# Mixer and cross attention in three rounded passes over four banks; the latent gate product split around the up-projections

## Chip, cores and metric

One core of one Trainium2 chip. The metric is device microseconds from the start to the end of the program; the figure of a kernel is the median of its runs. All inputs and the output are float32.

## The reference

A block on 256 tokens of width 1024, followed by a two-layer block over 256 context and 256 own tokens. Only the parts near the change are given.

```python
# first block, once; h = rms_norm(x), m = rms_norm(mem)
proj = h @ w_in                                  # 1024 -> 7 parts of 512
cb, cc, cx, hq, hf, hi, hg = split(proj, 7)      # parts 0 to 6
y_a = cb * causal_conv(cc * cx, conv_w)          # 3 taps
o = hgrn2_chunkwise(hq, (1 - lb) * sigmoid(-hf), hi, log(lb + (1 - lb) * sigmoid(hf)))
y_b = rms(o) * hgrn_norm * silu(hg)
x = x + concat(y_a, y_b) @ w_out                 # mixout
q, (k, v) = rms_norm(x) @ w_q, split(m @ w_kv)   # xq, xk, xv
x = x + softmax(q k^T / 16) v @ w_o              # 4 heads of 256; xo
x = x + moe(rms_norm(x))                         # 16 experts, top 2 of one group
# second block, two layers: three branches (neighbourhood, latent, differential)
# of attention; each branch's output is multiplied by silu(z), z = h @ w_z (512 wide).
# latent branch: ckv = h @ w (288), cq = h @ w (384), normed, then up-projected
# to q (768) and to k, v (1024)
```

## The kernel before

Five engine programs are written out by hand. Each engine runs its own program in order and they meet at semaphores. SyncE issues every load (`load_program`, line 206), TensorE multiplies (`tensor_program`, 345), ScalarE evacuates banks and evaluates functions (`scalar_program`, 970; all its activations show as L978), VectorE does norms, masks, maxima and sums (`vector_program`, 1382), GpSimd powers, rotations and some products (`gpsimd_program`, 2159).

Weights come in chunks of 1024 x 512 (2 MB) through a ring of four slots of `pool6` in the first block and of three later. `weight_chunks` (102) lists them in order with the step that frees each one's slot; SyncE issues chunk n once chunk n - 4 is used. In the two layers the chunks are halves of 512 rows (1 MB), keys "s0" and "s1".

PSUM has eight banks: G0, G1 for products, T0, T1 for transposes, S0, S1 for scores, O0, O1 for values. `use` (353) makes TensorE wait for the last reader of a bank.

A product in the first block is plain float32. `gemm_t` (450, records on L458) makes the transposed result: for each of two banks ("pair") and each of two blocks of 128 outputs, eight matmuls of 256 columns. `gemm_rows` (440, records on L446) makes rows: for each of two tiles of 128 tokens, eight matmuls of 512 columns. A float32 matmul leaves two records. In the two layers `gemm_split` (392) and `split_tile` (380, L387 to L389) use three rounded passes: weights and activations are each the sum of a rounded high part and the rest, and high x high, high x low and low x high are accumulated. ScalarE copies the high part of a half chunk (`high_parts`, 1174), and VectorE (L1956) or GpSimd (L2210) subtracts it to get the low part (`low_parts`), in place. `split_bank` (376) walks over G0, G1, O0, O1.

Order of the first block on TensorE: mix 4, mix 3 (transposed), mix 5 (rows); then four iterations, for parts 6, 1, 2, 0: `conditioning` (489, L496, a product for the second block's tables), in the first one also the turns of the memory tiles, `level_scores` (523, L541) of two of the eight levels, `turn_conditioning`, the product of the part. Level n goes through VectorE (`level_diff`, L1541 and L1545), ScalarE (exp), GpSimd (L2190, L2191), TensorE, and back to VectorE, which takes the scores (`take_scores`, 1548, L1553 and L1560) and so frees the banks S0 and S1. Then the hgrn output, mixout 0 and 1 (the second one's banks wait for `add_part`, L1629), xk 0 and 1, xv 0 and 1, the turns of the cross tiles, xq 0 and 1, eight units of attention (L610, L469, L626), the turns of the context tiles (ScalarE's `h_part` reads them), xo 0 and 1, the turns for the router, the router and the experts.

Order of the latent branch on TensorE: ckv, cq, z, the turns of the normed latents (VectorE reads them, L1978), up-projection uq, then per tile the turn of q heads and ukv, the turns of the key heads, attention (L820 and after). Key heads of own tokens are rotated by GpSimd (L2267) before they are turned. ScalarE reads z's banks with silu in `gate`, right after cq.

Of the kernel before, what the change touches and what calls it, by code (L numbers as in the profile page):

```python
# [13 lines left out]
F32 = mybir.dt.float32  # L14
F32R = mybir.dt.float32r
U32 = mybir.dt.uint32
ALU = mybir.AluOpType
# [84 lines left out]
def weight_chunks(w):  # L102
# [7 lines left out]
    for part in [4, 3, 5]:  # L110
        before.append((("mix", part), cols(w["w_in"][0], 512 * part, 512), ("mix", part, 1)))
    for n, part in enumerate([6, 1, 2, 0]):
        before.append((("ada", 0, n), cols(w["w_ada_2"][0], 512 * n, 512), ("ada", 0, n)))
        before.append((("mix", part), cols(w["w_in"][0], 512 * part, 512), ("mix", part, 1)))
    for half in range(2):
        before.append((("mixout", half), cols(w["w_out"][0], 512 * half, 512), ("mixout", half, TT - 1)))
    for n in range(2):
        before.append((("xk", n), cols(w["w_kv"][0], 512 * n, 512), ("xk", n, 1)))
    for n in range(2):
        before.append((("xv", n), cols(w["w_kv"][0], D + 512 * n, 512), ("xv", n, TT - 1)))  # L120
    for n in range(2):
        before.append((("xq", n), cols(w["w_q"][0], 512 * n, 512), ("xq", n, 1)))
    for n in range(2):
        before.append((("xo", n), cols(w["w_o"][0], 512 * n, 512), ("xo", n, TT - 1)))
# [81 lines left out]
def load_program(sp, k):  # L206
# [51 lines left out]
    for slot in range(MOE_RING):  # L258
        if slot < RING:
            held = [n for n in range(len(before)) if n % RING == slot][-1]  # L260
            sp.wait_ge(k.gemm_done.sem, k.gemm_done.at(*before[held][2]))
        else:
            sp.wait_ge(k.scores_done.sem, k.scores_done.at("x", TT - 1, HEADS1 - 1))
# [81 lines left out]
def tensor_program(pe, k):  # L345
# [18 lines left out]
    def split_weights(key, cols):  # L364

        if key[0] in ("na", "diff") and key[2:] in (("v", "s1"), ("q", "s0"), ("q", "s1")) or key[0] == "z" and key[2] != 1:
# [46 lines left out]

    def gemm_first(l, key):
# [25 lines left out]
    def gemm_rows(key, kt, cols, lhs, groups, out_cols=None):  # L440

        wt = weights(key, kt, cols)
        for step, tile, c0, n, reader in groups:
            bank = gemm_bank(*reader)
# [44 lines left out]
    def conditioning(l, n):  # L489
# [3 lines left out]
        bank = k.bank_of["ada", l, n] = gemm_bank(k.ada_rows_ready, l, n)  # L493
# [13 lines left out]
    mh = lambda c: k.ht[:, c, 0:TOK]  # L507
# [15 lines left out]
    def level_scores(n):  # L523
# [21 lines left out]
    gemm_t(("mix", 3), xh, (k.mix_read, 3))  # L545
    gemm_rows(("mix", 5), KT_D, 512, lambda c, t: tile_of_h(c, 2 + t),
              [(("mix", 5, t), t, 0, 512, (k.mix_read, 5, t)) for t in range(TT)])
    wait(k.silu_c)
    for n, part in enumerate([6, 1, 2, 0]):
# [7 lines left out]
        gemm_t(("mix", part), xh, (k.mix_read, part) if part not in (2, 0) else (k.conv_read, part))  # L557
# [2129 lines left out]
```

## Time and profile before

| | |
|---|---|
| median of 3 runs | 1866.45 us (1865.3 to 1867.78) |
| profiled execution, its own time | 1864.14 us |
| its span, first to last instruction | 1862.3 us |
| TensorE, VectorE, ScalarE, GpSimd busy | 1712.0, 764.2, 552.2, 503.5 us |
| mean granted TensorE clock | 0.976 |
| first block up to the experts' first product | 0 to about 354 us |
| experts | 354 to about 600 us |
| latent up-projections of layers 1 and 2 | from 888 and from 1561 us |

The page lists busy time and its share, 40 slices of the span, DMA queues, the chain that ended last, and groups of instructions. In a row of the timeline the numbers are the start and the length in microseconds; in brackets stands how long the engine was idle before and who released it. PE is TensorE, DVE VectorE, ACT ScalarE, POOL GpSimd.

### The profile page before, as it was taken

The page shows a single profiled execution, that of the slowest core. Times are in us where ns is not written, and L with a number is a line of the kernel's source. Part 1 is how long each engine was busy: PE and PEld are TensorE (multiplying, and loading weights), DVE is VectorE, ACT ScalarE, POOL GpSimd, SP SyncE. Part 2 cuts the span into 40 slices and gives each one's busy share as a digit, 9 for nine tenths or more (in the row PEclk, how much of TensorE's full clock was granted, in tenths as well). Part 3 has the DMA queues.
Part 4 walks back from the last instruction along what each step waited for, and adds up shares of the span by engine and source line. Part 5 has one row for each costly group of instructions (what it writes and reads, how often), then busy time and mean ns, then how long its engine had stood idle before and what let it go on. Part 6 is the DMA issues. An engine that isn't in the chain of part 4 may idle for free.

```text
span 1862.3 us, 21430 instructions
## 1 busy us (share of the span) xinstructions
PE 1712.0 (92%) x8338; PEld 1235.1 (66%) x8338; DVE 764.2 (41%) x1483; ACT 552.2 (30%) x991; POOL 503.5 (27%) x288
## 2 busy tenths in 40 slices
PE   7999988799998999999899999889989998899898
PEld 6686674534343786789567887568767685588676
DVE  3443022321212755502555332563576604454453
ACT  1310012010102226412364133551233622443452
POOL 0220000000002332023450254132334334626534
PEclk9999999799999999999999999999999998899999
DMA  8653310899997240013201224621324132032622
GB/s 305 220 210 136 135 46 30 335 415 393 412 393 306 74 135 24 24 43 111 68 1 68 68 90 158 226 69 46 122 85 149 46 118 95 23 122 93 215 80 91
DMA packets 90429, 269.14 MB, mean 145 GB/s; under 512 B 5344, under 2 KB 9696, under 8 KB 83680
## 3 DMA queue, kind: packets, MB, share of 16 engines
q1 hardware_dynamic: 90336, 267.85, 39.2%
q8 instruction: 64, 1.05, 0.2%
q14 instruction: 29, 0.24, 0.0%
HBM read 266.79 MB, written 1.05 MB: 144 GB/s over the span
## 4 chain that ended last, share of the span: by engine, by line
PE 80%; DVE 9%; ACT 4%; POOL 3%; issue 3%; DMA 1%; POOLq 0%; DVEq 0%; SPq 0%; ACTq 0%
PE bank L387 10%; PE bank L389 10%; PE bank L388 10%; PE bank L458 8%; PE bank L446 7%; PE bank L702 6%; PE bank L469 6%; PE bank L851 5%; PE bank L722 3%; PE bank L677 2%; PE bank L932 2%; PE bank L934 2%; PE bank L933 2%; PE bank L733 2%; PE bank L820 2%
## 5 line engine op out<-in xcount | busy, mean ns | idle before, releaser
L387 PE MATMUL bank<-split_ring,h_hi 128*128 128x512 f32 (+2 forms) x896 | 345.4, 385 | 18.5 <-POOL split_ring L2210 8.3
L388 PE MATMUL bank<-split_ring,h_hi 128*128 128x512 f32 (+2 forms) x896 | 343.0, 383 | 0.0
L389 PE MATMUL bank<-split_ring,h_lo 128*128 128x512 f32 (+2 forms) x896 | 342.9, 383 | 0.0
L2210 POOL TENSOR_TENSOR split_ring<-weights_qt_kt,split_ring 128x2048 fp32r<-128x2048 f32 (+2 forms) x38 | 163.4, 4302 | 464.0 <-ACT split_ring L978 445.1
L387 PEld LDWEIGHTS bank<-split_ring,h_hi 128*128 128x128 f32 x896 | 169.9, 190 | 51.9 <-issue 6.1
L389 PEld LDWEIGHTS bank<-split_ring,h_lo 128*128 128x128 f32 x896 | 170.0, 190 | 31.7
L388 PEld LDWEIGHTS bank<-split_ring,h_hi 128*128 128x128 f32 x896 | 170.2, 190 | 30.6
L2177 POOL TENSOR_TENSOR small<-small 128x1 f32<-128x1 f32 (+3 forms) x53 | 55.3, 1043 | 361.6 <-DVE small L1399 178.7
L458 PE MATMUL bank<-ht,weights_qt_kt 128*128 128x256 f32 x640 | 141.2, 383 | 1.6 <-DVE ht L1430 1.6
L469 PE MATMUL bank<-const,probs 128*128 128x128 f32 x608 | 104.7, 293 | 41.2 <-ACT probs L978 22.0
L469 PEld LDWEIGHTS bank<-const,probs 128*128 128x128 f32 x608 | 68.7, 145 | 110.0 <-ACT probs L978 78.5
L851 PE MATMUL bank<-v,probs 128*128 128x128 f32 x960 | 140.5, 287 | 0.0
L978 ACT ACTIVATE split_ring<-weights_qt_kt 128x2048 fp32r<-128x2048 f32 (+2 forms) x58 | 106.2, 1832 | 107.9 <-DMA weights_qt_kt<-in_w_in 87.5
L458 PEld LDWEIGHTS bank<-ht,weights_qt_kt 128*128 128x128 f32 x640 | 122.4, 192 | 19.4 <-DVE ht L1430 2.3
L978 ACT ACTIVATE head_rows<-bank 128x512 f32<-128x512 f32 (+2 forms) x92 | 47.3, 526 | 263.5 <-PE bank L389 84.2
L851 PEld LDWEIGHTS bank<-v,probs 128*128 128x128 f32 x960 | 119.9, 194 | 6.4 <-ACT probs L978 0.2
L2022 DVE TENSOR_REDUCE small<-bank 128x1 f32<-128x512 f32 (+1 forms) x144 | 86.4, 601 | 78.3 <-PE bank L833 44.9
L702 PE MATMUL bank<-weights_qt_kt,head_rows 128*64 128x512 f32 x512 | 111.6, 594 | 0.6 <-DVE head_rows L1789 0.6
L978 ACT ACTIVATE probs<-bank,small,q_rstd 128x512 f32<-128x512 f32 (+1 forms) x96 | 67.7, 706 | 67.3 <-DVE small L2027 66.7
L978 ACT ACTIVATE aux<-bank 128x512 f32<-128x512 f32 (+1 forms) x56 | 31.8, 567 | 187.6 <-PE bank L389 185.9
L702 PEld LDWEIGHTS bank<-weights_qt_kt,head_rows 128*64 128x64 f32 x512 | 36.1, 137 | 70.5 <-issue 69.7
L2324 POOL TENSOR_TENSOR split_ring<-weights_qt_kt,split_ring 128x2048 fp32r<-128x2048 f32 x18 | 82.2, 4567 | 1.4
(262 smaller groups left out, 2446.6 us busy)
## 6 DMA issues: line engine op xcount, KB each, us to landing
weights_qt_kt<-in_w_in SPq DMA_DIRECT2D x60, 1024.0 KB, 5.1
weights_qt_kt<-in_w_gate_flat SPq DMA_DIRECT2D x16, 2048.0 KB, 10.4
weights_qt_kt<-in_w_up_flat SPq DMA_DIRECT2D x16, 2048.0 KB, 14.4
weights_qt_kt<-in_w_down_flat SPq DMA_DIRECT2D x16, 2048.0 KB, 13.1
weights_qt_kt<-in_w_ada SPq DMA_DIRECT2D x12, 2048.0 KB, 8.0
weights_qt_kt<-in_w_in SPq DMA_DIRECT2D x7, 2048.0 KB, 10.5
weights_qt_kt<-in_w_br SPq DMA_DIRECT2D x12, 1024.0 KB, 7.5
weights_qt_kt<-in_w_kv SPq DMA_DIRECT2D x4, 2048.0 KB, 8.0
```

Source lines behind the costliest of these rows:

```text
L387: nc.tensor.matmul(out, h_hi, w_hi[:, c, :], start=(kt == 0), stop=False)
L388: nc.tensor.matmul(out, h_hi, w_lo[:, c, :], start=False, stop=False)
L389: mm = nc.tensor.matmul(out, h_lo, w_hi[:, c, :], start=False, stop=(kt == KT_D - 1))
L446: mm = nc.tensor.matmul(bank[:, 0:n], lhs(c, tile), wt[:, c, c0:c0 + n], start=(c == 0), stop=(c == kt - 1))
L458: mm = nc.tensor.matmul(bank[:, 256 * g:256 * g + 256], wt[:, c, P * f:P * f + P], rhs(c), start=(c == 0), stop=(c == KT_D - 1))
L469: mm = nc.tensor.transpose(bank[0:width, P * n:P * n + P], block, k.ident)
L702: mm = nc.tensor.matmul(bank[CAP * j:CAP * j + CAP, :], k.tokens[:, c, CAP * j:CAP * j + CAP], wts[j][:, c, :], start=(c == 0), stop=(c == ...
L851: mm = nc.tensor.matmul(bank[:, 0:P], k.probs_t[:, n % 2, P * c:P * c + P], k.v[:, c, vc:vc + P], start=(c == 0), stop=(c == last))
L978: return nc.scalar.activation(out, in_, func, **more)
L2022: ins = v.tensor_reduce(nmax, bank[:, 0:keys], X_AXIS, ALU.max, negate=True)
L2210: g.tensor_tensor(k.split_ring[:, slot, 0:n], k.pool6[:, slot * SLOT:slot * SLOT + n], k.split_ring[:, slot, HALF:HALF + n].bitcast(F32), ...
L2324: g.tensor_tensor(k.split_ring[:, slot, 0:HALF], k.pool6[:, slot * SLOT:slot * SLOT + HALF], k.split_ring[:, slot, HALF:SLOT].bitcast(F32) ...
```

## The change

In the first block, fourteen of seventeen projections (mix 3, 5, 6, 1, 2, 0, xk, xv, xq, xo) take three rounded passes; mix 4 and mixout stay float32. Their weights are loaded as 28 halves, each into a slot of the same ring of four. ScalarE makes each high part (`half_high`) and VectorE each low part (`half_low`); both calls are placed one by one between what these engines did before. The activations are split too: `mixer_hi/lo`, `mem_hi/lo`, `x_hi/lo`, `t_hi/lo` (the attention output, of which VectorE subtracts the low part per unit). The products use `split_bank`, so four banks, where they used two. The logarithm of f moves ahead of the copies of mix 3 on ScalarE. The turns of the cross tiles move between xv 0 and xv 1. On VectorE, ht_out of the cross tiles moves behind the context norm and the lambda dots. The first expert loads are issued slot by slot from the end of the cross scores on.

In the latent branch the first half of z stays before the turns of the latents; its four (layer 2: two) banks are held, the second half comes after the up-projections and before the turns of the key heads. The up-projections use S0 and S1, and ScalarE's `gate` moves behind the evacuation of ukv.

```diff
+    def add_halves(name, n, of, c0):
+        src = cols(of, c0, 512)
+        before.append(((name, n, "s0"), src[:, 0:KT_S, :], ("first", name, n)))
+        before.append(((name, n, "s1"), src[:, KT_S:KT_D, :], (name, n, 1)))
...
+    def gemm_t_split(key, rhs, reader):
+        banks = [split_bank(*reader, pair) for pair in range(2)]
+        for part in range(2):
+            w_hi, w_lo = split_weights((*key, "s%d" % part), 512)
+            for pair in range(2):
+                k.bank_of[(*key, pair)] = banks[pair]
+                for g in range(2):
+                    out = banks[pair][:, TOK * g:TOK * g + TOK]
+                    f = slice(P * (2 * pair + g), P * (2 * pair + g) + P)
+                    for c in range(KT_S):
+                        kt = KT_S * part + c
+                        h_hi, h_lo = (side(kt) for side in rhs)
+                        nc.tensor.matmul(out, w_hi[:, c, f], h_hi, start=(kt == 0 and g == 0), stop=False, skip_group_check=True)
+                        nc.tensor.matmul(out, w_hi[:, c, f], h_lo, start=False, stop=False, skip_group_check=True)
+                        mm = nc.tensor.matmul(out, w_lo[:, c, f], h_hi, start=False, stop=(kt == KT_D - 1), skip_group_check=True)
...
-        gemm_t(("mix", part), xh, (k.mix_read, part) if part not in (2, 0) else (k.conv_read, part))
+        gemm_t_split(("mix", part), (rows_hi, rows_lo), (k.mix_read, part) if part not in (2, 0) else (k.conv_read, part))
...
+    wait(k.mem_split)
+    mem = (k.mem_hi, k.mem_lo)
     for n in range(2):
-        gemm_t(("xk", n), mh, (k.cross_read, "xk", n))
+        gemm_t_split(("xk", n), (lambda kt: k.mem_hi[:, kt, :], lambda kt: k.mem_lo[:, kt, :]), (k.cross_read, "xk", n))
     for n in range(2):
-        gemm_rows(("xv", n), KT_D, 512, tile_of_h,
-                  [(("xv", n, t), t, 0, 512, (k.cross_read, "xv", n, t)) for t in range(TT)])
-    for t in range(TT):
-        turn_normed("cross", t)
+        gemm_split(("xv", n), 512, [(("xv", n, t), t, (k.cross_read, "xv", n, t)) for t in range(TT)], lhs=mem)
+        if n == 0:
+            for t in range(TT):
+                turn_normed("cross", t)
...
@@ tensor_program, latent branch
-                gate_product()
+                z_banks = {}
+                gate_half(0, z_banks)
...
                 for t in late:
                     turn_heads("mla", "q", t)
                     keys_values(t)
+                gate_half(1, z_banks)
                 for t in early + late:
                     turn_heads("mla", "k", t)
...
@@ vector_program, mixer
         ht_out("mem", t, P * t, col("mem_norm", 0, 8))
+    half_low(("mix", 6, "s0"))
     for n in range(0, len(LEVELS), 2):
+        half_low(("mix", (6, 1, 2, 0)[n // 2], "s1"))
         take_scores(n)
         take_scores(n + 1)
...
         if n == 4:
             conv_products()
+        if n < 6:
+            half_low(("mix", (1, 2, 0)[n // 2], "s0"))
...
@@ vector_program, cross attention
+    half_low(("xk", 0, "s0"), ("xk", 0, "s1"))
+    wait(k.mem_high)
+    v.tensor_tensor(k.mem_lo, k.ht[:, :, 0:TOK], k.mem_hi.bitcast(F32), ALU.subtract).then_inc(k.mem_split.sem, k.mem_split.step())
     add_to_x("mixout")
+    half_low(("xk", 1, "s0"))
     for t in range(TT):
         norm("cross", t, k.x_rows[:, t, :])
-    for t in range(TT):
-        ht_out("cross", t, TOK + P * t, col("xattn_norm", 0, 8))
+    half_low(("xk", 1, "s1"), ("xv", 0, "s0"), ("xv", 0, "s1"))
...
@@ scalar_program, after the attention units
+    half_high(("xo", 1, "s1"))
```

## Rows read from the trace of the kernel before

**Rows 1.** The page: TensorE busy first, then the granted clock in 40 slices.
```profile
PE 1712.0 (92%) x8338; PEld 1235.1 (66%) x8338; DVE 764.2 (41%) x1483; ACT 552.2 (30%) x991; POOL 503.5 (27%) x288
...
PEclk9999999799999999999999999999999998899999
```

**Rows 2.** The page: the chain that ended last, shares by engine.
```profile
PE 80%; DVE 9%; ACT 4%; POOL 3%; issue 3%; DMA 1%; POOLq 0%; DVEq 0%; SPq 0%; ACTq 0%
```

**Rows 3.** TensorE's timeline: xk and xv; start, length, line, shapes, records.
```profile
178.32 27.79 PE L458 MATMUL bank<-ht,weights_qt_kt 128*128 128x256 f32 x128
205.95 27.63 PE L446 MATMUL bank<-weights_qt_kt,ht 128*128 128x512 f32 x64
```

**Rows 4.** Stretches: length, busy us and records of each engine, granted clock, DMA.
```profile
604.17:614.62 10.45, 10.45 (x48) 8.65 (x47) 8.57 (x14) 0.60 (x1) 1.41 (x2) 1.00 0.17 70
...
620.80:625.50 4.70, 4.70 (x12) 3.64 (x11) 4.49 (x4) 0.18 (x1) 3.19 (x1) 0.50 0.00 0
925.00:930.00 5.00, 2.41 (x11) 1.94 (x12) 1.56 (x2) 1.13 (x2) 4.84 (x6) 0.63 0.15 58
```

**Rows 5.** TensorE's timeline: rounded passes of 288 columns.
```profile
832.23 0.29 PE L388 MATMUL bank<-split_ring,h_hi 128*128 128x288 f32 x1
...
833.83 0.29 PE L388 MATMUL bank<-split_ring,h_hi 128*128 128x288 f32 x1
```

**Rows 6.** Groups by form: count, busy us, mean ns, idle before.
```profile
L978 ACT ACTIVATE split_ring<-weights_qt_kt 128x2048 fp32r<-128x2048 f32 x50 | 95.6, 1913 | 100.8 <-DMA weights_qt_kt<-in_w_in 80.4 <-DMA weights_qt_kt<-in_w_out 20.3
```
```profile
L2078 DVE TENSOR_TENSOR y_hi<-weights_qt_kt,y_hi 128x2048 fp32r<-128x2048 f32 x6 | 13.7, 2288 | 0.9 <-ACT y_hi L978 0.8
```

**Rows 7.** DMA issues: count, KB each, us to landing.
```profile
weights_qt_kt<-in_w_in SPq DMA_DIRECT2D x60, 1024.0 KB, 5.1
```

**Rows 8.** Timeline: two mixer iterations, then y ready and mixout 1.
```profile
70.11 13.98 PE L458 MATMUL bank<-ht,weights_qt_kt 128*128 128x256 f32 x64
...
84.02 1.92 PE L496 MATMUL bank<-weights_qt_kt,sc 128*32 128x512 f32 x16
...
87.07 0.73 DVE L1560 COPY_PREDICATED y<-aux,bank 128x512 f32<-128x512 uint32 x1 [11.48 <-PE bank L541]
...
90.25 13.98 PE L458 MATMUL bank<-ht,weights_qt_kt 128*128 128x256 f32 x64
...
157.92 1.12 DVE L1621 SCALAR_TENSOR_TENSOR aux<-bank,cols,head_rows 128x128 f32<-128x128 f32 x4 [2.75 <-PE bank L469]
...
164.59 13.90 PE L446 MATMUL bank<-weights_qt_kt,aux 128*128 128x512 f32 x32
```

**Rows 9.** Timeline: context norm to lambda dots; turns before and after xo.
```profile
236.83 1.22 DVE L1648 CUSTOM_DVE_ANT_0 v<-ctx_rows 128x1024 f32<-128x1024 f32 x1
...
243.81 0.23 DVE L1476 TENSOR_SCALAR rowv<-rowv 128x128 f32<-128x128 f32 x1
...
291.34 0.63 PE L469 MATMUL bank<-const,v 128*128 128x128 f32 x4 [1.31 <-ACT o L978]
...
325.07 1.59 PE L469 MATMUL bank<-const,probs 128*128 128x128 f32 x8 [3.29 <-DVE probs L1415]
```

**Rows 10.** Timeline: latent branch of layer 1, then two rows of layer 2.
```profile
862.40 4.69 DVE L1971 TENSOR_SCALAR o<-o,small 128x256 f32<-128x256 f32 x1 [0.66 <-POOL small L2177]
...
883.84 0.75 DVE L1978 TENSOR_TENSOR weights_qt_kt<-bank,cols 128x256 f32<-128x256 f32 x2 [9.28 <-PE bank L469]
...
917.71 3.60 PE L446 MATMUL bank<-weights_qt_kt 128*128 128x512 f32 x8
...
927.57 5.72 PE L469 MATMUL bank<-const,head_rows 128*96 128x128 f32 x24 [4.05 <-POOL head_rows L2267]
...
934.07 1.13 PE L820 MATMUL bank<-weights_qt_kt 96*128 96x256 f32 x4 [0.77 <-ACT weights_qt_kt L978]
...
1557.55 0.76 DVE L1978 TENSOR_TENSOR weights_qt_kt<-bank,cols 128x256 f32<-128x256 f32 x2 [3.86 <-PE bank L469]
...
1600.71 3.78 PE L820 MATMUL bank<-weights_qt_kt 96*128 96x512 f32 x4 [0.77 <-ACT weights_qt_kt L978]
```

More of the change, by code:

```diff
@@ L364, in split_weights @@
     def split_weights(key, cols):
-        if key[0] in ("na", "diff") and key[2:] in (("v", "s1"), ("q", "s0"), ("q", "s1")) or key[0] == "z" and key[2] != 1:
+        if key[0] in ("mix", "xk", "xv", "xq", "xo") or key[0] in ("na", "diff") and key[2:] in (("v", "s1"), ("q", "s0"), ("q", "s1")) or key[0] == "z" and key[2] != 1:
             wait(k.weights_split_dve, *key)
@@ L898, in tensor_program @@
                           [(("mla", l, "uq", t, half), t, 384 * half, 384, (k.proj_read, "mla", l, "uq", t, half))
-                           for t in late for half in range(2)])
+                           for t in late for half in range(2)], pick=latent_bank)
                 for t in early:
@@ L986, in scalar_program, with half_high @@
     activate(k.lb, k.lb_raw, ACT.Sigmoid).then_inc(k.lb_ready.sem, k.lb_ready.step())
+    def half_high(*keys):
+        for key in keys:
+            slot, value = k.landed[key]
+            act.wait_ge(k.slot_loaded[slot], value)
+            activate(k.split_ring[:, slot, HALF:SLOT], k.pool6[:, slot * SLOT:slot * SLOT + HALF], ACT.Copy)\
+                .then_inc(k.weights_high.sem, k.weights_high.step(*key))
+    wait(k.ht_ready, "mixer", TT - 1, 1)
+    for part in range(2):
+        ins = activate(k.mixer_hi[part], k.ht[:, KT_S * part:KT_S * part + KT_S, TOK:2 * TOK], ACT.Copy)
+    ins.then_inc(k.mixer_high.sem, k.mixer_high.step())
+    half_high(("mix", 3, "s0"), ("mix", 3, "s1"))
     for pair in range(2):
@@ L994, in scalar_program @@
         activate(k.kk[:, at], bank, ACT.Sigmoid, scale=-1.0).then_inc(k.mix_read.sem, k.mix_read.step(4, pair))
+        if pair == 0:
+            half_high(("mix", 5, "s0"))
+    wait(k.f_ready)
+    activate(k.lf, k.lf, ACT.Ln).then_inc(k.logf_ready.sem, k.logf_ready.step())
+    half_high(("mix", 5, "s1"))
     for pair in range(2):
@@ L1510, in vector_program, with half_low @@
         ht_out("mixer", t, TOK + P * t, col("mix_norm", 0, 8))
+    def half_low(*keys):
+        for key in keys:
+            slot, _ = k.landed[key]
+            wait(k.weights_high, *key)
+            v.tensor_tensor(k.split_ring[:, slot, 0:HALF], k.pool6[:, slot * SLOT:slot * SLOT + HALF],
+                            k.split_ring[:, slot, HALF:SLOT].bitcast(F32), ALU.subtract)\
+                .then_inc(k.weights_split_dve.sem, k.weights_split_dve.step(*key))
+    wait(k.mixer_high)
+    for part in range(2):
+        ins = v.tensor_tensor(k.mixer_lo[part], k.ht[:, KT_S * part:KT_S * part + KT_S, TOK:2 * TOK],
+                              k.mixer_hi[part].bitcast(F32), ALU.subtract)
+    ins.then_inc(k.mixer_split.sem, k.mixer_split.step())
+    half_low(("mix", 3, "s0"))
     dve.wait_ge(k.mem_loaded, 16)
-    for t in range(TT):
-        norm("mem", t, k.ctx_rows[:, t, :])
+    norm("mem", 0, k.ctx_rows[:, 0, :])
+    half_low(("mix", 3, "s1"))
+    norm("mem", 1, k.ctx_rows[:, 1, :])
     for pair in range(2):
```

178 lines of the change are left out of this document (132 added, 46 removed).

## Prediction

> **What bounds the kernel now.** I read the page first, for the share of each engine and the clock in 40 slices [rows 1], then the chain that ended last [rows 2], then TensorE's timeline stage by stage, and last what sits between its products. TensorE is busy 92% of the span and 80% of the chain is its own work; the clock is full almost everywhere. So a product's time is paid in full, and a microsecond off a product comes back unless TensorE then waits for someone. In the mixer and cross attention the products are float32: the two transposed ones of xk (64 matmuls of 256 columns, each recorded in two halves) fill 27.79 us, the two row products of xv (32 matmuls of 512 columns) 27.63 [rows 3]. Layers 1 and 2 already use the three-pass form. The two stages to change have idle ScalarE, VectorE and DMA (VectorE 41%, ScalarE 30% overall), which is what hides the splitting.
>
> **Part 1, the products alone.** A float32 matmul of 256 columns takes 27.79/64 = 434 ns, one of 512 takes 27.63/32 = 863 ns [rows 3]. Rounded passes of 512 columns follow each other by 10.45/46 = 227 ns [rows 4] (48 records, one begun before the stretch), those of 288 columns by (833.83 - 832.23)/12 = 133.3 ns [rows 5] (first and last of 13). The line through both is 107 ns per 256 columns plus 13. The new transposed products use 256 columns, a shape of which there is no row. Its bounds: not below 106.7 ns (256 columns at 2.4 GHz, the slope of the rows), not above 133.3 ns if a fixed cost such as the weight load takes over. I take 120, by the line, since it is nearest to 288 columns.
> Transposed product: before 32 x 434 = 13.9 us, after 96 x 0.120 = 11.5: 2.4 less, nine of them (mix 3, 6, 1, 2, 0, xk, xq): 21. Rows product: before 16 x 863 = 13.8, after 48 x 0.227 = 10.9: 2.9 less, five of them (mix 5, xv, xo): 14.5. Together **35.5 us** if nobody waits; with 133.3 ns it is 24, with 106.7 ns 47.
> The Trainium skill, TensorE: Matmul & The Clock Gate, Back-to-back issue gap, puts a warm matmul at N/2.4 + 2.5 ns; that is an estimate of 109.2 ns at 256 columns, with which the sum would be 864 x 10.8 ns = 9.3 us larger. At 288 columns it says 122.5 where the row has 133.3, so I don't use it.
>
> **Part 2, who feeds them.** Each of 28 half chunks needs a 1 MB load (5.1 us to landing [rows 7]), a ScalarE copy (1.9) and a VectorE subtraction (2.3) [rows 6]: 9.3 us after its slot is free, plus queueing. TensorE takes 5.5 to 5.8 us per half and the ring has four, so 17 us pass before the slot must be ready. In total ScalarE gets 54 us and VectorE 64 us more, plus the activations' own splits; the ring itself isn't late. What is late is the order on the queues, since both engines run in program order:
> (a) *First mixer iteration.* VectorE now has the two lows of mix 6 between the mem tiles' ht_out and take_scores(0). Level 1's scores wait for that copy's bank. Before, mix 6 began at 70.11 [rows 8]. mix 3 and mix 5 end 5.3 us sooner (2.4 + 2.9), but the two lows (4.6 us) stand before the copy: **4.7 us** are given back, mix 6 begins at 69.5. Both halves' highs are ready by then (slots freed 45.6 and 51.1, plus 5.1 and 1.9 and ScalarE's queue, 59).
> (b) *The three others.* The low of the current product's second half stands ahead of take_scores(2n). Its slot frees only when the first half of the product before is read: 5.8 us before that product's end, so landing is 0.7 us before the end; ScalarE first reads the product's last bank (0.6 + 0.2), then copies (1.9), VectorE subtracts (2.3): ready 5.1 us after the product's end. Before, conditioning began at 84.02 and the taking copy at 87.07, 3.05 us later; from there to the product at 90.25 it took 3.2 [rows 8]. So each product starts 2.05 us later after its predecessor's end; the last 2.5, as it waits for conv_products' second half and two lows: **6.6** for three. Mixer: 5 x 2.4 + 2.9 = 14.9, minus 4.7 and 6.6: 3.6 us ahead at mix 0's end.
> (c) *mixout.* After y is ready (157.92 + 1.12 [rows 8], now 155.4) VectorE does two lows and mem_lo (6.9 us) before it adds the first half to x (0.7): 163.0. mixout 1, which reuses that bank, could start at 164.59 - 3.6 = 161.0 [rows 8]: **2.0** lost.
> (d) *xv.* The turns of cross now stand between the two xv products and wait for ht_out, which VectorE reaches only after the context norm and lambda dots (236.83 to 244.04, 7.2 us [rows 9]), an exp on ScalarE, about 1 us of small scalings and two lows (4.6). VectorE is through with xv 0's last low at 198.2 (slot free 188.9, plus 5.1, 1.9, 2.3) and so arrives at 211.4, with xv 0 ending at 211.3. The turns then cost about what they cost before: nothing taken, bounds -0.7 and 2. xk and xq run dense.
> (e) *Before xo.* ScalarE copies the last half (1.9) ahead of the first h_part: **1.9**, and 0.5 for the half in front of the first exp. The attention units themselves keep their pace: the new 0.43 us subtraction on VectorE sits in the 2 us in which TensorE does a turn, values and scores.
> (f) *After xo.* Because both tiles are now accumulated over two halves, the last tile overlaps the first tile's norm by 2.7 us and not 6.9. The second tile's turn came after 3.29 us of idle [rows 9], now 4.2: **0.9**. The expert loads start earlier, which saves nothing: routing hides them already.
> Sum: 35.5 - 4.7 - 6.6 - 2.0 - 2.4 - 0.9 = 18.9.
> (g) *Clock.* The idle 4.6 us of (a) is as long as those after which the granted clock read 0.63 [rows 4, 10], and dense work after another gap ran at 0.50 for 4.7 us [rows 4]: about **2.6** lost behind (a), between 0 and 2.6 at each of the gaps of 3 us in (d) and (e), of which I take none in the sum. That leaves **16.3** for the front part.
>
> **Part 3, the latent gate.** In layer 1, TensorE stands 4.05 us before the key heads' turns, for GpSimd's rotation, and attention starts at 934.07 [rows 10]. Half of z (10.9 us, 48 passes) moves behind the up-projections, so everything that feeds that rotation starts sooner. How much: VectorE's first latent operation was at 883.84 after 9.28 idle, so it can move by 9.3 and not 10.9 [rows 10]. The up-projections ended at 917.71 + 3.60 [rows 10], so the z half ends at 921.3 - 9.3 + 10.9 = 922.9. ScalarE then has its last silu (0.8) and eight head copies of 0.7, so attention starts at 929.3: **4.8**. In layer 2 half of z is 5.5 us; VectorE had 3.86 idle and attention started at 1600.71 [rows 10], with the same waits ahead; all of it moves by 3.86, and the turns behind it run warm (0.6): **4.5**. Both attentions now start warmer than 0.63 [rows 4]: 0.7 and 1.5, bounds 0 and 4. The up-projections use the score banks, free there. The loads behind z's second slot come 30 us later and are used after attention. Total **11.5**, bounds 7 and 15.
> VectorE is free that late because a 0.35 us scaling took 4.69 beside GpSimd's subtraction [rows 10]. The Trainium skill, SBUF — State Buffer, SBUF: two separate sides, says GpSimd and VectorE share a port pair that is locked for a whole instruction; the trace agrees.
>
> **Sum.** 16.3 + 11.5 = 27.8; I take off 1.3 for small waits not listed: 26.5. The profiled execution is 1864.14 us (span 1862.3, 1.8 us around it), so 1837.6 there. The median shown is 2.3 us above that execution: 1866.45 - 26.5 = **1840 us**.
>
> **Rivals.** *R1, gaps cost less:* the clock stays full in (a), the attentions start fully warm, passes come nearer 115 ns (4.3 us more): 1831 to 1835. For it: the engine holds full clock over idles of 1.3 us [rows 9]. *R2, the queues cost more:* cold clock at (d), (e) and mixout too (7.8), and lows that run beside GpSimd's level products. Those lows take whole instructions longer: as the 4.69 us row shows, one may stand behind a 1.3 to 2 us product, three times 1.4 beyond the cover that the wait for the second half gives, 4.2 us. Alone that gives 1844, with the clock 1852. The Trainium skill, SBUF — State Buffer, SBUF: two separate sides, states that lock as a rule. *R3, the latent split gives nothing*, because z's second half replaces the wait, as it would if GpSimd's chain didn't move: 11.5 less, 1851. Against it: VectorE was idle before its first latent operation. *R4, slower:* the 256-column pass. It has half the columns per weight load. If a pass cost 150 ns, 864 of them would eat 26 of the gain; if it cost the same as 512 columns (226.7), they'd add 92 us: 1932. For it only that the shape has no row; against it that 288 columns already cost 133.3. *R5:* the products stay float32 or the gate unsplit; the diff shows the opposite.
>
> **Chances.** Main case (1835 to 1845) 0.60, R1 0.15, R2 0.16, R3 0.04, R4 0.05. I leave out R4 and the end of R2: 1831 to 1850. The measurement can tell about 0.2%, 3.7 us, from no change: faster 0.92, same 0.03 (R2 and R3 together), slower 0.05.
>
> **What would show it.** Right: 256-column passes 120 ns apart; mix 6 starting near 69.5 with 4.6 us idle before level 1's scores; xq ending near 249; latent attention of layer 1 starting 4.8 us less after cq than before. Wrong: passes above 133 ns, waits on slots' loads inside a product, or the key heads still waiting for GpSimd.

## The result, and the profile after

The kernel after takes 1844.96 us (median of 4 runs, 1843.04 to 1845.54), the kernel before 1866.67 on the same chip: a ratio of 0.9882 with a 95% interval of 0.9865 to 0.9899, 21.7 us less. The forecast was 1840, 26.5 less. A second set of runs gave 1843.20 and 0.9870 (0.9854 to 0.9886), so the shortfall is 3 to 5 us. In the profiled execution (1845.52 us, span 1843.7) the gain is 18.6 us.

The page of the kernel after: span, busy time, the granted clock. It answers to [rows 1].

```profile
span 1843.7 us, 22259 instructions
...
PE 1686.4 (91%) x8706; PEld 1251.6 (68%) x8706; DVE 838.0 (45%) x1523; ACT 608.3 (33%) x1023; POOL 504.5 (27%) x288
...
PEclk9999997899999999999999999999999998899999
```

TensorE is busy for 25.6 us less (1712.0 to 1686.4), but the span is only 18.6 shorter: 7 us came back as waits. ScalarE has 56 and VectorE 74 us more to do (54 and 64 forecast, plus the activations' own splits).

TensorE's timeline after. Start, length, engine and line, shapes, records; in brackets the idle time ahead and who ended it. Two early passes of mix 3 and its last, then the first mixer iteration (level 1's scores, mix 6) and the second (conditioning, the second level's scores).

```profile
35.23 0.28 PE L430 MATMUL bank<-mixer_hi,split_ring 128*128 128x256 f32 x1
35.35 0.28 PE L431 MATMUL bank<-mixer_lo,split_ring 128*128 128x256 f32 x1
...
46.27 0.28 PE L432 MATMUL bank<-mixer_hi,split_ring 128*128 128x256 f32 x1
...
67.87 3.76 PE L568 MATMUL bank<-weights_qt_kt 128*128 128x128 f32 x16 [5.05 <-DVE y L1674]
...
71.91 0.36 PE L430 MATMUL bank<-mixer_hi,split_ring 128*128 128x256 f32 x1
...
83.58 1.92 PE L524 MATMUL bank<-weights_qt_kt,sc 128*32 128x512 f32 x16
...
89.19 2.02 PE L568 MATMUL bank<-weights_qt_kt 128*128 128x128 f32 x16 [1.70 <-DVE y L1681]
```

The rounded passes of 256 columns follow each other by 0.12 us: 92 steps from 35.23 to 46.27. That was the term with no row before, taken as 120 ns. A transposed product now takes 11.67 us (71.91 to 83.58) where it took 13.9 [rows 8]. The price stands beside it: 5.05 us of idle ahead of level 1's scores, and then 16 matmuls in 3.76 us that take 2.02 in the next iteration. 1.70 us of idle come in each of the next two, 2.07 in the fourth.

VectorE in the same stretch: low parts (L1619) ahead of the copies of the level scores (L1674, L1681), two in the first iteration, the second half's in the next.

```profile
62.65 4.48 DVE L1619 TENSOR_TENSOR split_ring<-weights_qt_kt,split_ring 128x2048 fp32r<-128x2048 f32 x2
67.05 0.68 DVE L1674 COPY y<-bank 128x512 f32<-128x512 f32 x1
...
86.12 2.29 DVE L1619 TENSOR_TENSOR split_ring<-weights_qt_kt,split_ring 128x2048 fp32r<-128x2048 f32 x1 [1.74 <-ACT split_ring L1034]
88.33 1.48 DVE L1681 COPY_PREDICATED y<-aux,bank 128x512 f32<-128x512 uint32 x2
```

The waits around mixout and xo, after. They answer to [rows 8] (mixout 1) and [rows 9] (the turns ahead of xo and after it).

```profile
166.01 2.38 PE L474 MATMUL bank<-weights_qt_kt,aux 128*128 128x512 f32 x5 [1.64 <-DVE x_rows L1754]
...
278.75 0.63 PE L497 MATMUL bank<-const,v 128*128 128x128 f32 x4 [2.88 <-ACT o L1034]
...
281.53 0.63 PE L390 MATMUL bank<-split_ring,t_hi 128*128 128x512 f32 x1
...
309.06 1.97 PE L497 MATMUL bank<-const,probs 128*128 128x128 f32 x8 [2.94 <-DVE probs L1518]
```

The second turn after xo comes at 309.06 and not 325.07: the front part is 16.0 us ahead (16.4 in the second execution), against a forecast of 16.3.

The latent branches, after: TensorE in layer 1 and in layer 2. They answer to [rows 10].

```profile
861.15 0.74 PE L497 MATMUL bank<-const,o 128*128 128x128 f32 x4 [2.00 <-DVE weights_qt_kt L2125]
...
865.47 18.17 PE L474 MATMUL bank<-weights_qt_kt,aux 128*128 128x384 f32 x48 [0.65 <-DVE aux L2125]
...
918.06 1.13 PE L863 MATMUL bank<-weights_qt_kt 96*128 96x256 f32 x4 [0.84 <-ACT weights_qt_kt L1034]
...
1538.85 1.09 PE L497 MATMUL bank<-const,o 128*128 128x128 f32 x4 [6.59 <-DVE weights_qt_kt L2125]
...
1579.80 1.44 PE L497 MATMUL bank<-const,head_rows 128*96 128x128 f32 x8 [2.65 <-POOL head_rows L2414]
1582.02 1.22 PE L863 MATMUL bank<-weights_qt_kt 96*128 96x512 f32 x1 [0.77 <-ACT weights_qt_kt L1034]
```

The 4.05 us of idle ahead of layer 1's key heads [rows 10] are gone. But two new waits stand ahead of the latents' turns, 2.00 and 6.59 us, both for VectorE. VectorE and GpSimd beside them, layer 1:

```profile
848.38 4.69 DVE L2118 TENSOR_SCALAR o<-o,small 128x256 f32<-128x256 f32 x1 [0.66 <-POOL small L2324]
...
860.58 0.76 DVE L2125 TENSOR_TENSOR weights_qt_kt<-bank,cols 128x256 f32<-128x256 f32 x2
...
848.31 4.61 POOL L2357 TENSOR_TENSOR split_ring<-weights_qt_kt,split_ring 128x2048 fp32r<-128x2048 f32 x1
```

VectorE's first latent operation (L2125) no longer waits: its chain of norms is now what TensorE waits for. In that chain an operation that takes 0.35 us elsewhere takes 4.69, beside GpSimd's low part of the gate's second half of weights.

The granted clock in the stretches behind these waits (length, busy us and records of each engine, clock, DMA): the mixer's first iteration, the up-projection of layer 1, that of layer 2.

```profile
57.00:72.00 15.00, 9.51 (x64) 7.24 (x63) 8.57 (x9) 2.99 (x3) 1.93 (x2) 0.77 0.59 211
...
865.50:883.50 18.00, 18.00 (x49) 10.38 (x50) 6.25 (x9) 3.43 (x7) 6.43 (x12) 0.86 0.00 0
...
1542.00:1559.00 17.00, 16.72 (x41) 8.65 (x42) 6.86 (x10) 3.94 (x10) 6.54 (x12) 0.88 0.00 1
```

Of its two levels, 1.2 and 2.4 GHz, the clock was at the lower one for part of each ("cold" from here on): 0.86 is 28% of the stretch.

### The profile page after: what moved, and what is told of

Read it like the earlier page. It is cut to its first block, busy times and chain, and to the rows that moved or that the text cites. A ratio compares the mean times of both kernels' runs of the same rounds, so it can differ in the third digit from the quotient of the medians.

```text
span 1843.7 us, 22259 instructions
## 1 busy us (share of the span) xinstructions
PE 1686.4 (91%) x8706; PEld 1251.6 (68%) x8706; DVE 838.0 (45%) x1523; ACT 608.3 (33%) x1023; POOL 504.5 (27%) x288
## 4 chain that ended last, share of the span: by engine, by line
PE 79%; DVE 10%; ACT 4%; issue 3%; POOL 2%; DMA 1%; POOLq 0%; DVEq 0%; SPq 0%; ACTq 0%
PE bank L389 11%; PE bank L391 11%; PE bank L390 11%; PE bank L745 6%; PE bank L497 6%; PE bank L894 5%; PE bank L474 3%; PE bank L765 3%; PE bank L430 2%; PE bank L431 2%; PE bank L432 2%; PE bank L988 2%; PE bank L990 2%; PE bank L989 2%; PE bank L720 2%
## 5 line engine op out<-in xcount | busy, mean ns | idle before, releaser
L1034 ACT ACTIVATE split_ring<-weights_qt_kt 128x2048 fp32r<-128x2048 f32 (+2 forms) x86 | 159.5, 1857 | 175.3 <-DMA weights_qt_kt<-in_w_in 102.4
L1034 ACT ACTIVATE aux<-bank 128x512 f32<-128x512 f32 x48 | 28.7, 598 | 185.4 <-PE bank L391 185.4
L1034 ACT ACTIVATE probs<-bank 128x512 f32<-128x512 f32 (+1 forms) x152 | 77.6, 510 | 13.4 <-PE bank L497 13.4
L1619 DVE TENSOR_TENSOR split_ring<-weights_qt_kt,split_ring 128x2048 fp32r<-128x2048 f32 x28 | 64.9, 2333 | 34.2 <-ACT split_ring L1034 34.1
```

Source lines behind the costliest of these rows:

```text
L1034: return nc.scalar.activation(out, in_, func, **more)
L1619: v.tensor_tensor(k.split_ring[:, slot, 0:HALF], k.pool6[:, slot * SLOT:slot * SLOT + HALF], k.split_ring[:, slot, HALF:SLOT].bitcast(F32) ...
```

## The experiments

All times are medians. The ratio is to the kernel before on the same chip; intervals are 95%. To compare versions inside the latent branch, one figure is read from each trace: from the last pass of the query latent's product (384 columns) to the first attention score.

| | layer 1 | layer 2 | ratio to before | us |
|---|---|---|---|---|
| before | 72.7 | 64.7 | 1 | 1866.7 |
| after | 70.6 | 61.4 | 0.9882 (0.9865 to 0.9899) | 1844.96 |
| after, second set | 70.4 | 61.4 | 0.9870 (0.9854 to 0.9886) | 1843.20 |
| gate split alone | 70.3 | 61.3 | 0.9960 (0.9948 to 0.9972) | 1857.74 |
| after, gate whole | 72.3 | 63.8 | 0.9900 (0.9886 to 0.9915) | 1847.08 |
| after, gate tile ahead | 66.2 | 60.2 | 0.9856 (0.9843 to 0.9868) | 1838.32 |
| after, low part behind | 70.3 | 61.4 | 0.9875 (0.9859 to 0.9890) | 1843.61 |
| after, low part clear | 66.2 | 56.9 | 0.9826 (0.9813 to 0.9840) | 1834.14 |

**The second set.** The first trace of after takes 260.6 us from layer 1's first product (587.0) to the latent gate (847.6).

> The kernel after once more, unchanged, as the yardstick for the edits below and for two readings of its trace. Reading 1: the 2.2 us that its first trace lost between the first product of layer 1 and the latent gate (260.6 us where four other kernels took 257.7 to 258.4) were chance; here 258.4. Reading 2: they belong to the change: 260 again. Either way TensorE stands 2.0 us ahead of the latents' turns in layer 1 and the up-projection takes 17.3 to 18.0 us, and 6.6 in layer 2. Time 1845.

It took 258.3; in all the other traces the stretch is 257.7 to 259.4. So the 2.2 us came with that one execution, and no part of the change is blamed for them. That the profiled gain (18.6) is under the medians' (21.7) has mostly another source: before's profiled execution, 1864.14, lies 2.5 us under its median of 1866.67, and after's only 0.6 above its own.

**The gate split alone, and the gate whole.** Part 3 by itself on the kernel before, and taken out of the kernel after. The second edit is shown without the banks and ScalarE's `gate`, which go back with it; the first is its reverse on the kernel before:

```diff
-                z_banks = {}
-                gate_half(0, z_banks)
+                gate_product()
...
-                gate_half(1, z_banks)
```

> The kernel before with the latent gate split alone (projections stay float32). Theory A, from the trace of after: VectorE's latent operations move up by 9.3 us in layer 1 and 3.8 in layer 2, as forecast, but the shorter cover leaves TensorE idle for 2.0 and 6.6 us ahead of the latents' turns, and in layer 1 the up-projection behind runs cold (18.2 instead of 15.75 us). Part 3 is then worth 3.4 + 3.2 = 6.6 us: 1860.1, with those idles in the trace. Theory B: Part 3 gives its 11.5 us and the shortfall arose in other stages: 1855.2. Theory C: it gives nothing by itself: 1866.7.

> The kernel after with the latent gate whole again, ahead of the up-projections, and its banks as before. Theory A: 6.6 us more than after, 1851.6, no idle over 0.5 us ahead of the latents' turns, and 4 us idle ahead of the key heads' turns again. Theory B: 11.5 us more, 1856.5. Theory C: 1845.

Alone it gives 0.4% (0.28 to 0.52), 5.2 to 9.7 us. By the traces it shortens the way to attention by 2.4 us in layer 1 and 3.4 in layer 2 (table), and in its trace too the up-projection of layer 1 runs cold (17.3 us, against 15.6 with the gate whole). TensorE stands 2.09 and 8.17 us ahead of the latents' turns, where theory A had 2.0 and 6.6. So the worth is theory A's: its 6.6 lies in the interval, 11.5 outside it, and so does nothing at all. Taken out of after, it costs 2.1 to 3.9 us by the medians, where A expected 6.6 and B 11.5; by the traces the gate whole is 1.7 to 1.9 us behind the two of after in layer 1 and 2.4 in layer 2, some 4.2 together. B is out. The edit's worth beside the other parts, 4 us, is smaller than alone by less than the intervals can separate. With the gate whole, TensorE stands 1.15 and 4.05 us ahead of the key heads again, as before.

**A gate tile ahead.** One of four tiles of the second half (in layer 2 one of two) before the turns:

```diff
                 gate_half(0, z_banks)
+                gate_half(1, z_banks, tiles_of(l, "q")[:1])
...
-                gate_half(1, z_banks)
+                gate_half(1, z_banks, tiles_of(l, "q")[1:])
```

> The kernel after with one token tile of the gate's second half (12 passes, 2.7 us) ahead of the up-projections as well; the other tiles stay behind. Theory A (the new idle of 2.0 us ahead of the turns in layer 1 cools the clock, and that costs 2.4 us in the up-projection): the idle goes, the up-projection starts 0.7 later and ends 1.7 earlier, less is left of the gate behind it, attention of layer 1 starts 4.4 us earlier; layer 2 unchanged, since 3.8 of its 6.6 us idle stay: 1840.5. Rival: the clock is low there whatever TensorE did, or GpSimd's rotation sets attention's start: 1843.3 to 1845.7.

TensorE in this kernel, layer 1, and its clock in the up-projections of both layers:

```profile
860.49 0.74 PE L497 MATMUL bank<-const,o 128*128 128x128 f32 x4 [0.46 <-DVE weights_qt_kt L2126]
...
864.40 15.75 PE L474 MATMUL bank<-weights_qt_kt,aux 128*128 128x384 f32 x48 [0.65 <-DVE aux L2126]
```

```profile
864.00:880.00 16.00, 15.60 (x49) 9.18 (x50) 6.60 (x10) 3.44 (x7) 6.43 (x12) 1.00 0.00 1
1537.00:1552.00 15.00, 15.00 (x44) 7.93 (x45) 6.96 (x10) 4.17 (x11) 6.54 (x12) 1.00 0.00 0
```

With 2.7 us more of work in front, the 2.00 us of idle become 0.46, the clock is 1.00, and the same 48 matmuls take 15.75 us and not 18.17. Attention comes 4.4 and 4.1 us sooner than in the two traces of after; 4.4 was expected. Layer 2 gave 1.2 where nothing was expected: there too the up-projection is warm now (14.7 us, where after took 16.7). The time is 1838.3, 5 to 7 us under after, for 4.4 expected. The wait thus cost 1.5 us by itself and 2.4 in the clock of the products behind it; a later trace, below, shows that this second part is not the same in every execution.

**GpSimd's low part behind the norms, and clear of them.** The first kernel moves one subtraction of GpSimd behind the last latent norm; the second makes it wait until VectorE has also taken the turned latents.

```diff
                         power(1, "latent", l, part, t)
-                    if part == "ckv":
-                        low_parts(("z", l, b, "s1"))
+                low_parts(("z", l, b, "s1"))
```

```diff
                         power(1, "latent", l, part, t)
+                wait(k.latent_turned, l, "cq", tiles_of(l, "q")[-1])
                 low_parts(("z", l, b, "s1"))
```

> The kernel after, with GpSimd's low part of the gate's second half of weights (4.6 us, in the trace of after at 848.3 and 1529.8, between the norms' small operations of the latents) moved behind the last latent norm; with the gate split, its product runs over 30 us later. Theory A: that low part holds up VectorE's 0.35-us operation beside it for 4.7 us, and the whole chain of latent norms behind it by 4.3 us; the whole gate hid this before the change, half of it does not. Without it the idle of 2.0 us ahead of the turns in layer 1 goes, with the 2.4 us of cold clock in the up-projection (4.4 us), and in layer 2 the idle falls from 6.6 to 2.3, with 0 to 1.5 us of clock (4.3 to 5.8): 9 to 10 us less than after, 1834. The 4.7-us row becomes 0.35. Rival 1: VectorE's long operation has another cause, no change: 1844. Rival 2: the low part now collides with the rotation or arrives late for the gate's second half, half of the gain: 1839.

The first kernel, VectorE and GpSimd, layer 1:

```profile
853.80 4.72 DVE L2118 TENSOR_SCALAR v<-v,small 128x384 f32<-128x384 f32 x1 [0.66 <-POOL small L2324]
...
853.73 4.57 POOL L2357 TENSOR_TENSOR split_ring<-weights_qt_kt,split_ring 128x2048 fp32r<-128x2048 f32 x1
```

No gain, 1843.6: the expectation failed, though not its mechanism. GpSimd came free for the low part exactly where VectorE began its last scaling, 0.07 us later, and that one took 4.72 us in place of the earlier one. All others in the chain take 0.42. That the two meet is no accident: each scaling waits for a power of GpSimd's (`POOL small`), and GpSimd's next instruction in the queue is then the low part. The Trainium skill, SBUF — State Buffer, SBUF: two separate sides, says that GpSimd and a VectorE instruction in a two-port mode or with two SBUF inputs contend for one port pair, and that whichever starts first has it for its whole instruction. The trace agrees: GpSimd starts 0.07 us ahead, and the scaling ends 0.22 us behind it.

> The run with the low part behind the latent norms changed nothing, because that low part then started 0.07 us ahead of VectorE's last latent operation, which took 4.72 us in its turn. Here GpSimd first waits until VectorE has taken the last turned latent; then nothing of the chain is left to hold up. Theory A (an operation of VectorE that begins beside GpSimd's 4.6-us low part stands until it ends, and that stretches the chain ahead of the up-projection): the 4.7-us row goes, in layer 1 the idle of 2.0 us and 2.0 to 2.4 us of cold clock with it, attention of layer 1 starts 4 us earlier; in layer 2 the idle of 5.6 to 6.6 falls to 1.3 to 2.3 and up to 2 us of clock follow: 8 to 10 us less than after, 1834 to 1836. Rival: the low part beside the up-projection holds up VectorE's query squares or GpSimd's rotation, and through them the key heads: 1839 to 1842.

The second kernel: VectorE and GpSimd in layer 1, then TensorE in layer 1 and 2.

```profile
855.41 0.42 DVE L2118 TENSOR_SCALAR v<-v,small 128x384 f32<-128x384 f32 x1 [0.66 <-POOL small L2324]
...
863.23 4.50 POOL L2357 TENSOR_TENSOR split_ring<-weights_qt_kt,split_ring 128x2048 fp32r<-128x2048 f32 x1 [7.85 <-DVE aux L2125]
...
859.30 0.74 PE L497 MATMUL bank<-const,o 128*128 128x128 f32 x4 [0.46 <-DVE weights_qt_kt L2125]
...
1529.20 0.74 PE L497 MATMUL bank<-const,o 128*128 128x128 f32 x4 [2.30 <-DVE weights_qt_kt L2125]
```

Now the 4.7 us are gone. Ahead of the turns stand 0.46 and 2.30 us of idle in place of 2.00 and 6.59, and attention starts 4.2 and 4.5 us sooner than in after. The time is 1834.1, 9 to 11 us less, as theory A had it. The kernel with the gate whole has the same stall, but there 10.9 us more of gate product cover it. Against that kernel the way to attention is now 6.1 and 6.9 us shorter, 13 together, where Part 3 had promised 9.3 up to that point and 11.5 with the clock behind it: the split brings that much, but only once this stall is out of the way.

**The scores' copies first.** Steps (a) and (b): VectorE's low parts go behind the copies, the second half's between the two exponent differences.

```diff
-    half_low(("mix", 6, "s0"))
     for n in range(0, len(LEVELS), 2):
-        half_low(("mix", (6, 1, 2, 0)[n // 2], "s1"))
         take_scores(n)
+        if n == 0:
+            half_low(("mix", 6, "s0"))
         take_scores(n + 1)
         if n + 2 < len(LEVELS):
             level_diff(n + 2)
+        half_low(("mix", (6, 1, 2, 0)[n // 2], "s1"))
+        if n + 2 < len(LEVELS):
             level_diff(n + 3)
```

> The kernel after with VectorE's order in the four mixer iterations changed: the low parts that stand ahead of the level scores' copies go behind the copies (first iteration: both; the others: the second half's), between copies and the exponents' differences. Theory A (the idles of 5.05, 1.70, 2.07 and 0.88 us ahead of the second level's scores come from those low parts alone, as in steps (a) and (b) of the forecast, and the cold clock behind the first one): 4.2 + 1.2 + 1.6 + 0.4 and 1.7 of clock less, 1836. Rival: ScalarE's high parts or GpSimd's level products set the pace there, and the waits only change places: 1843 to 1845. A second rival: a low part arrives late inside the product (wait on the second half's weights), 2 us in an iteration: 1845 to 1850.

TensorE in this kernel: first iteration, second iteration, mixout 1.

```profile
63.78 2.02 PE L568 MATMUL bank<-weights_qt_kt 128*128 128x128 f32 x16 [0.88 <-DVE y L1674]
...
66.00 0.36 PE L430 MATMUL bank<-mixer_hi,split_ring 128*128 128x256 f32 x1
...
77.67 1.92 PE L524 MATMUL bank<-weights_qt_kt,sc 128*32 128x512 f32 x16
79.53 4.11 PE L568 MATMUL bank<-weights_qt_kt 128*128 128x128 f32 x32
...
153.12 1.10 PE L474 MATMUL bank<-weights_qt_kt,aux 128*128 128x512 f32 x2 [1.64 <-DVE x_rows L1756]
```

The idle ahead of level 1's scores falls from 5.05 to 0.88 us, those scores take 2.02 us and not 3.76, and in the other iterations both levels run without a gap (the 32 matmuls from 79.53). From product to product it is now 17.83 us (66.00 to 83.83), in after 19.50. Mixout 1 begins at 153.12, 12.9 us before after's 166.01 and 11.2 before the second execution's 164.29. The time is 1832.2, a ratio of 0.9817 (0.9804 to 0.9830), 11 to 13 us less, where 9 were expected; the expectation had counted 2.8 of the three idles of 1.70, 1.70 and 2.07 us, and all of them went. Both rivals are out: the wait didn't change places, and no product waits for a late low part.

**xo's last high part later, mixout's first half first.** Steps (e) and (c):

```diff
-    half_high(("xo", 1, "s1"))
     wait(k.ada_ready, 0)
     for t in range(TT):
         for half in range(2):
             h_part(0, t, half, k.ctx_h[:, t])
...
+    half_high(("xo", 1, "s1"))
...
+    for t in range(TT):
+        add_part("mixout", 0, t)
     half_low(("xk", 0, "s0"), ("xk", 0, "s1"))
```

> The kernel after with two parts moved. ScalarE's last high part for the output projection of cross attention goes behind the two tiles of layer 1's rows, not ahead of them (step (e)); VectorE adds mixout's first half to x before the low parts of the next product, not after them (step (c)). Theory A: both waits are as steps (c) and (e) had them: the idle of 1.64 us before mixout's second half and 1.57 of the 2.88 us before the turns of layer 1's rows go, and the output projection starts with up to 1.2 us less of cold clock: 3.2 to 4.4 less, 1841. Rival: the low part now comes late for the output projection's last quarter or for x's norm, and the gain is given back: 1845.

TensorE in this kernel: mixout 1 directly behind mixout 0, then the turns and xo's first passes.

```profile
164.02 1.45 PE L474 MATMUL bank<-weights_qt_kt,aux 128*128 128x512 f32 x3
...
275.09 0.63 PE L497 MATMUL bank<-const,v 128*128 128x128 f32 x4 [1.31 <-ACT o L1034]
...
277.88 0.63 PE L390 MATMUL bank<-split_ring,t_hi 128*128 128x512 f32 x1
```

Both waits go as expected: 1.64 to nothing, 2.88 to the 1.31 of [rows 9]. That is 3.2 us. The ratio is 0.9846 (0.9830 to 0.9862), 1838.1, 5 us under the 1843.2 of the same set, with intervals that overlap. The second half of the theory failed: xo still starts with passes of 0.63 us, which take 0.39 at full clock. In this trace its cold start doesn't hang on that 1.57 us.

**All together.** Two versions: scores first, the two moves of the last run, and either the gate tile ahead or the low part clear of the norms. A third has the low part only behind the norms.

> The three edits that paid or should pay, together: VectorE's copies of the level scores ahead of the low parts (12 us by itself), one tile of the gate's second half ahead of the up-projections (5 to 6 us), and the two moves of the run before (3.2 to 4.4 us). If they are independent: 1845 - 12 - 5.5 - 3.5 = 1824. If the stages share a limit (the loads of weights, which now have to arrive 13 us earlier in the front part, or a clock that falls elsewhere): 1828 to 1832.

> The level scores' copies ahead of the low parts, the two moves for the output projection and mixout, and GpSimd's low part behind the latent norms in place of the gate tile ahead of the up-projections. If the stages are independent and theory A of the run before holds: 1844 - 12 - 5 - 9.5 = 1817.5, 3 us under the version with the gate tile (1820.4). If rival 1 holds: 1826 to 1828.

> The same in the version that has the level scores' copies first and the two moves for the output projection and mixout. If theory A holds and the stages are independent: 1822.9 - 9 = 1814, and it beats the version with the gate tile ahead (1820.4). If the rival holds: 1818 to 1821.

With the gate tile: 1820.4 us, 0.9743 (0.9729 to 0.9757). With the low part behind: 1822.9, 0.9777 (0.9760 to 0.9793). With the low part clear: 1821.9, 0.9749 (0.9735 to 0.9763). The first was expected at 1824 and reached it; it is 47 us under before and 23 under after. The second came between its two expectations, 1817.5 and 1826 to 1828. The last was to be 1814, from the second's 1822.9, and is not: its runs (1816.8 to 1822.4) can't be told from the first version's.

The traces show where the missing us are. All three versions have the same front part. The second turn after xo, in the second version and in the last, and the clock over xo in the second and the first:

```profile
289.96 1.09 PE L497 MATMUL bank<-const,probs 128*128 128x128 f32 x8 [2.94 <-DVE probs L1518]
...
294.64 1.97 PE L497 MATMUL bank<-const,probs 128*128 128x128 f32 x8 [2.94 <-DVE probs L1518]
```

```profile
263.00:285.00 22.00, 22.00 (x98) 17.89 (x96) 5.65 (x7) 6.36 (x11) 0.46 (x1) 1.00 0.76 293
...
266.00:290.00 24.00, 23.68 (x99) 19.12 (x97) 5.95 (x8) 6.42 (x11) 0.54 (x1) 0.93 0.71 274
```

The way to attention became 2.4 and 4.3 us shorter from the second version to the last (68.65 and 61.4 to 66.2 and 57.1), as intended. But in the second version's trace the same front part is 4.7 us shorter, 1.4 in mix 4, 1.7 in the cross attention units and 1.6 in xo, and another 1.3 up to the experts. In the units and in xo this is the granted clock: from 241.0 to 247.3 it read 0.73 in the last version's trace, and 1.00 for the same work in the second's. In mix 4 it read 1.00 in both, so the cause there is open. The missing us thus come with the execution and not with the edit: the 1814 was counted from a version whose trace ran unusually warm. Whether its other executions did too no trace shows. The first and the last have the same front part, 294.64, and there the last's profiled execution is 3.4 us shorter (1822.4 against 1825.84), by the 3.7 us of layer 2. Why one execution keeps full clock where another doesn't stays open.

The second version's trace also has the 2.0-us wait in layer 1:

```profile
840.55 1.08 PE L497 MATMUL bank<-const,o 128*128 128x128 f32 x4 [2.00 <-DVE weights_qt_kt L2131]
...
845.32 15.75 PE L474 MATMUL bank<-weights_qt_kt,aux 128*128 128x384 f32 x48 [0.73 <-DVE aux L2131]
```

Here the turns behind the wait run cold, but the 48 matmuls are back at 15.75 us. In the six other traces with this wait they take 17.4 to 18.2 us; in the six where it is 0.46 us, 15.75. Against 66.2 us without the wait, the way to attention is 2.4 us longer here and 4.0 to 4.4 in the six: behind the same wait the clock costs 0.9 us in this one and 2.4 to 2.8 in those.

## Why the prediction came out as it did

The time lies in the range, but 3 to 5 us of gain were missing. By steps, with the clock loss named where it is one; where there are two figures, they are those of the two executions of after:

| step | forecast | measured |
|---|---|---|
| Part 1, a 256-column pass | 120 ns | 120 ns |
| (a) first iteration, idle | 4.7 given back, 4.6 idle | 5.05 idle; without it 0.88 |
| (g) cold clock behind (a) | 2.6 | 1.7 and 2.7 |
| (b) product to product | 19.8 | 19.5 |
| (c) mixout | 2.0 | 1.64 |
| (d) turns inside xv, xq's end | 249 | 250.3 and 248.6 |
| (e) before xo | 1.9, no clock | 1.57, and 1.1 and 2.4 of clock |
| (f) second turn after xo | 0.9 | 0.6 |
| front part | 16.3 | 16.0 and 16.4 |
| Part 3, layer 1, to attention | 4.8 | 2.1 |
| layer 1, clock in attention | 0.7 | 1.4 and 0.5 |
| Part 3, layer 2, to attention | 4.5 | 3.3 |
| layer 2, clock in attention | 1.5 | 0 |

**The front part held.** The pass cost of a shape a little outside the two known ones, taken from the line through both, was exact. (a) and (b) were sized from the queue order alone, and the run with the copies first shows that they were all of it but 0.88 us. The sizes hold too: mix 6 began at 71.91 and not 69.5, but 1.1 us of that are mix 4, whose 16.9 us were 15.8 in the second execution; the rest is the clock that (g) had set aside. (c), (e) and (f) were right in size. At (e) I had taken no clock loss; xo's first passes of 0.63 us instead of 0.39 show that one was there. From its first pass to its last xo took 22.8 and 24.1 us, and 21.7 in the one execution that ran it warm, so the loss is 1.1 and 2.4 us. Behind the shorter wait of 1.31 us it was 1.2 to 1.6 in three traces and nothing in the fourth; the wait's length alone doesn't set it. That the total of the front part still fits is partly luck: the three idles of (b) are 5.5 us where 6.6 were taken, (c), (e) and (f) 1.0 us less than forecast, and that pays for xo.

**Part 3 is the step that failed: 11.5 forecast, 6.8 by the rows above (6.1 in the second execution).** It said that VectorE's first latent operation can move by 9.3 and 3.86 us, and it did: 883.84 to 860.58 and 1557.55 to 1538.27 are 9.3 and 3.9 once the 13.9 and 15.4 us are taken off by which the whole stage came sooner. What it left out is that TensorE moves more than VectorE. In layer 1 the turns could start 10.9 us sooner; 10.9 - 9.3 and the 0.46 us that stood there anyway are the new 2.0. In layer 2 half of the gate wasn't 5.5 us but 7.2, partly cold, and TensorE had waited ahead of the second half for its low part, as this row of its timeline in the kernel before shows:

```profile
1549.86 0.50 PE L387 MATMUL bank<-split_ring,h_hi 128*128 128x512 f32 x1 [2.60 <-POOL split_ring L2210]
```

So 7.2 + 2.6 - 3.9 + 0.46 = 6.4 of the 6.59 us. I gave this idle time no price, as long as the key heads' wait behind it seemed to take it up. In layer 1 it also let the clock fall: the up-projection took 18.0 and 17.6 us in the two executions where 15.6 had been its time, and the gate tile ahead brings that back. In layer 2 the turns and the up-projection ran cold too (0.88; 16.7 us, in the kernel before 16.4), and attention started as cold as before, its first scores 3.78 us as in [rows 10], so the 1.5 us of clock did not come. In layer 1 the tenth group of TensorE, counted from the first scores, came 5.8 us after them and not 7.3, twice the 0.7 that I took; in the second execution it came after 6.8, so a part of that too is the execution's. Rival R3 named the right kind of cause, a wait in place of the one removed, but neither its place (ahead of the up-projections, not behind) nor its size.

**The row that I read and didn't use.** The 4.69-us row of [rows 10] stood in the prediction as the reason for VectorE being free late. It was counted as given. But the change itself makes it avoidable, since with the gate split its second half of weights isn't needed before 900.31, 47 us after it is ready, and it makes it costly, since the product that covered it has moved. Clearing it is worth 9 to 11 us, about half of what the whole change gained.

**R1 and R2.** The 4.2 us of R2, low parts of VectorE held up by GpSimd's level products, came small: two low parts of 2.93 us where the free ones take 2.3. R1's warm clock didn't come, nor did R4's slow pass. R1's reason, that the engine holds full clock over idles of 1.3 us, is contradicted where that wait stands ahead of xo: with it, xo started cold in three traces of four.

## What to carry to other kernels

When part of a product is moved away because something behind it waits, ask what it was covering in front. The new wait is the cover that is lost minus the time by which the waited-for chain can move; it has a price of its own, and if TensorE's clock falls behind it, the stretch that follows pays again. And when high-precision splits are added to an engine that also hands banks back, put the hand-backs first: two orders of the same instructions on VectorE differ here by 11 to 13 us, about half of what the change brought.

## What the runs showed of the hardware

- A scaling of VectorE of 0.35 or 0.42 us takes 4.6 to 4.7 where it starts 0.07 us after GpSimd's 4.6-us subtraction; moved by 7.4 us, counted from the end of the query latent's product, the subtraction held up the last such operation in its place. Where VectorE had nothing to do beside it (863.23 to 867.7) it held nothing up.
- Behind 2.0 us of idle ahead of the turns in layer 1 the granted clock read 0.86 over the next 18 us, and 0.88 in the second execution; with 0.46 us in its place it read 1.00. The up-projection took 17.4 to 18.2 us behind the 2.0-us wait in six traces and 15.75 in a seventh.
- Executions of one kernel differ where nothing differs in order. Layer 1's first product to its latent gate took 260.6 and 258.3 us, with the granted clock at 0.92 and 0.97 over 587 to 700 us. Mix 4 took 16.9 and 15.8 us with the clock reading 1.00 in both. One and the same front part came out at 289.96 and 294.64. A single trace can't decide a question of 2 us.
